# Windowed attention in a two-layer streaming encoder: block-diagonal queries, the sink as a score column, query projections cut in halves

## Chip, cores and metric

One Trainium2 chip, 8 cores, one launch. Core c computes 128 prompt tokens of its own, a halo of 64 before them, the 16 meta tokens and one sample of 16 tokens (224 columns in layer 0, of which 144 go on through layer 1). There is no exchange between the cores, and all read the same weights. The metric is the device time of the slowest core, in microseconds (us).

## The reference, cut to what matters

Layer 0 is an mLSTM mixer and a SwiGLU feed-forward; then one shared K/V projection with rotary keys; layer 1 is the attention below and a feed-forward. All is float32.

```
q = rope(xn @ w_q)                      # 16 heads of 64, 4 for each of 4 K/V heads
# a prompt query of chunk n (64 tokens) sees: 16 meta keys, chunk n-1, chunk n, and a sink
p = softmax([q.k_meta, q.k_local, sink]);  out = p_meta @ v_meta + p_local @ v_local
# a sample query sees: 16 meta keys, 64 cached keys, its own 16 keys, and a sink
y = out @ w_o
```

## The kernel before

Every weight matrix comes as 512 KB blocks (128 x 1024 float32) in one fixed order on SyncE's queue into four `raw` slots. For each block ScalarE writes a rounded high part (`ring_hi`, L389) and VectorE the rest (`ring_lo`, L1149), into a ring of six. `split_to(... + AHEAD)` puts these splits by hand between an engine's other instructions: at group j the block five places ahead is split. VectorE's split of a block waits for ScalarE's, SyncE's load of block i waits for the split of block i-4, and ScalarE's split waits until TensorE has used the block six places back.

A projection group (`group`, with `wide`, L795 and L796) makes 128 output features: for each of 8 input blocks a matmul of the high weights with the high and low inputs side by side (288 columns in layer 1) and one of the low weights with the high inputs (144). Its end raises `used`; ScalarE then takes the first half of the bank (L456) and VectorE adds the second (L1246).

Layer 1's attention works in nine items: eight head pairs (`STEPS` 0 to 7, one for each group `q1` of the query projection) and one for all heads of the sample. The orders on the engines are written out by loops over `N_ATT` = 13 steps:

- TensorE, step i: the group of q pair i; `swap_halves` of pair i-1 for the rotary part (L1032); `values` of item i-4 (L1088, L1089); `scores` of item i-2 (L1052, L1053); `probs_t` of item i-3 (L1072).
- ScalarE, step i: `probs_out` of item i-4 (L632, L633), the exponentials of item i-3 (L615, L624), the first half of q pair i, one `ring_hi` split, the attention output's rounding of item i-4 (L642).
- VectorE, step i: sums and reciprocal of item i-3 (L1589, L1591), second half of q pair i (L1246), sine of pair i-1 (L1541), low part of item i-4's output (L1597), row maxima of item i-2 (L1572, L1579, L1582), one `ring_lo` split (L1149).
- GpSimd, step i: normalising the probabilities of item i-3 (L320), rotary sum of pair i-1 (L720), cosine of pair i (L714).

Scores are computed for each head of a pair by a matmul over that head's 64 rows with all 208 keys; a matmul with 2 rows (`row_hi`, `mask_hi`) first writes the window mask into the bank. Keys outside a query's window go through the exponential as well. The sink is not a column: it enters the maximum and the sum by small VectorE and ScalarE instructions. The sample's item comes eighth (bank 0 and 1) and pair 7 last. The out-projection `o1` (8 groups) starts when all nine items are rounded (`x_lo[5]`). After each `o1` group `residual` adds two halves to h (L1470, L1473), makes the next input's low part (L1154) and splits one block, on VectorE; the first feed-forward group waits for all eight of these.

Before the first q group, TensorE waits for VectorE's sine products of the keys (`ev`, L1541), which have the bank's number in the same counter.

Of the kernel before, what the change touches and what calls it, by code (L numbers as in the profile page):

```python
# [51 lines left out]
SKEYS = CKEYS + TS  # L52
Y_DVE = 5
# [44 lines left out]
STEPS = (0, 1, 2, 3, 4, 5, 6, 8, 7)  # L98
N_ATT = len(STEPS) + 4

NORM_DVE = 6
# [7 lines left out]
def at_step(n):  # L109
    return 0 <= n < len(STEPS)  # L110


def abreast(n):

    return [n] if 0 <= n < len(STEPS) - 2 else [n, n + 1] if n == len(STEPS) - 2 else []


def score_bank(n):

    return 0 if STEPS[n] == 8 else 4  # L120

# [5 lines left out]
          ("sinks", (QH,)), ("sinks_s", (KVH,)), ("m_in", (1,))]  # L129
# [7 lines left out]
MASK_ROW = 32  # L137
# [8 lines left out]
def _build(nc, a, ctx):  # L146
# [11 lines left out]
    def region(start, *tensors):  # L158
# [13 lines left out]
    xb = sb("xb", [P, KD, 2, N0], F32R)  # L172
    xah, xal, xbh, xbl = xa[:, :, 0, :], xa[:, :, 1, :], xb[:, :, 0, :], xb[:, :, 1, :]
# [9 lines left out]
    acc = sb("square_sum", [P, N0])  # L183
# [38 lines left out]
    (q1, k1, vt1, vc, kc, cosr, sinr, ra, rb, rt), f2 = region(  # L222
        f1, ("q1_t", [P, KD, N1], F32), ("k1_t", [P, 2, N0], F32), ("v1_tm", [P, 2, 256], F32), ("v_cache", [P, 256], F32),
        ("k_cache", [P, 2, CKEYS], F32), ("cos_r", [P, N0], F32), ("sin_r", [P, N0], F32), ("rope_a", [P, 2, N0], F32),
        ("rope_b", [P, 2, N0], F32), ("rope_t", [P, 2, N0], F32))
    (sm, pt, qsm, ssm, pts, st, y, msink, mask_hi, row_hi), f3 = region(
        f2, ("probs_b", [P, 2, 2, KEYS], F32), ("probs_t", [P, 2, 512], F32), ("q_sample", [P, 2, 64], F32),
        ("probs_s", [64, KVH, SKEYS], F32), ("probs_s_t", [P, 512], F32), ("softmax_stats", [P, 9, 5, 4], F32),
        ("y", [P, KD, N1], F32), ("minus_sinks", [P, QH + KVH], F32), ("mask_hi", [2, KEYS], F32R), ("row_hi", [2, P], F32R))
# [4 lines left out]
    def field(name, rows=P):  # L234
# [6 lines left out]

    window_mask = small[MASK_ROW:MASK_ROW + OWN // CHUNK, FIELD_AT["sel"][0]:FIELD_AT["sel"][0] + P + KEYS]
# [25 lines left out]
    tabs, rope_sum, swapped, rope_cos, rpe = sem("rope_tables"), sem("rope_sum"), sem("rope_swapped"), sem("rope_cos"), sem("rope_e")  # L268
    half_d, tgd, qd, od, ktc, kl_done = (sem(x) for x in ("half_d", "tg_d", "q_d", "o_d", "kt_copied", "k_local_d"))
    half_n = [0]  # L270
    scd, smx, row_max, sink_d, es_d, ch3, rcp, nrm, ptd, pte, pvd, qsmd, att_c = (sem(x) for x in (
        "score_d", "score_max", "row_max", "sink_d", "exp_sink", "sum_chain", "recip", "normed", "probs_t_d", "probs_t_ev",
        "pv_d", "q_smp", "attn_consts"))
# [40 lines left out]

    def normalise(engine, n, done):

        z = STEPS[n]
        x, w = (sm[:, n % 2], KEYS) if z < 8 else (ssm[:], SKEYS)
        u, r = x.shape[1], x.shape[0]
        engine.tensor_tensor(x, x, st[0:r, z, 4, 0:u].unsqueeze(2).to_broadcast([r, u, w]), ALU.mult).then_inc(done, 1)  # L320

    with nc.Block() as block:
# [3 lines left out]
        def _(sp):  # L326
# [30 lines left out]
            sp.dma_start(kc[:], a["k_cache"]).then_inc(cache_ld, 16)  # L357
            sp.dma_start(vc[0:CKEYS, :], a["v_cache"]).then_inc(cache_ld, 16)
            stream(STREAM_OF[AT["dn0", 0]], STREAM_OF[AT["gu1", 8]])
            sp.wait_ge(ev, G_Q1)  # L360
            sp.wait_ge(rpe, N_KK)
            sp.dma_start(a["k_out"], k1[:]).then_inc(kv_out, 16)
            sp.dma_start(a["v_out"], vt1[0:HT]).then_inc(kv_out, 16)
# [7 lines left out]
            sp.wait_ge(kv_out, 32)  # L371
# [4 lines left out]
        def _(act):  # L376
# [24 lines left out]
            def roots(n, c0):  # L401
                act.wait_ge(stat_done, n + 1)
                act.activation(rms[:, c0:N0], psum[:, 4, c0:N0], ACT.Sqrt, scale=1.0 / D, bias=epsc[:, 0:1])\
                    .then_inc(root, 1 if n in BY_TOKEN else 2)
                if n in BY_TOKEN:
                    act.activation(rmsc[0:HT, :], psum[0:HT, 4, N0:N0 + 2], ACT.Sqrt, scale=1.0 / D, bias=epsc[0:HT, 0:1])\
                        .then_inc(root, 1)
# [186 lines left out]
            def rope_first(n, g, c0, done):  # L594

                if n >= 2:
                    act.wait_ge(rope_cos, n - 1)
                    act.wait_ge(swapped, n - 1)
                first_half(rt[:, n % 2, 0:N0 - c0], done, g % 4, c0)

            split_to(up_to(AT["kk", 1] + AHEAD))
            for j in range(N_KK):
                rope_first(j, G_KK + j, 0, (used, AT["kk", j] + 1))
            roots(2, 0)
            split_to(up_to(AT["vv", 1] + AHEAD))

            def exponentials(n):

                z, bank = STEPS[n], score_bank(n)
                act.wait_ge(row_max, n + 1)  # L610
                if z < 8:
                    if n >= 2:
                        act.wait_ge(ptd, n - 1)
                    for u in range(2):
                        act.activation(sm[:, n % 2, u, :], psum[:, bank + u, 0:KEYS], ACT.Exp, scale=SCORE_SCALE,  # L615
                                       bias=st[:, z, 1, u:u + 1], accum_out=st[:, z, 3, u:u + 1])
                else:
                    for kv in range(KVH):
                        c0 = SKEYS * (kv // 2)
                        act.activation(ssm[:, kv, :], psum[0:64, bank + kv % 2, c0:c0 + SKEYS], ACT.Exp, scale=SCORE_SCALE,  # L620
# [1053 lines left out]
def core_constants(c):  # L1674
# [17 lines left out]
    if first < 0:  # L1692
        near &= key_chunk[None, :] >= 0
# [82 lines left out]
```

## Time and profile before

| | |
|---|---|
| median of three runs | 647.47 us (643.5 to 651.5) |
| the profiled execution | 642.96 us, the slowest core's span 641.1 us |
| spans of the cores | 632.0 to 641.1 us, median of one die 637.0, of the other 637.7 |
| TensorE busy | 601.7 us (94%) in 3955 matmuls |
| VectorE, ScalarE, GpSimd busy | 445.2, 360.6, 74.8 us |
| weights and the rest from memory | 110.25 MB, 176 GB/s over the span |

All rows are of core 6, the slowest. A row of the timeline gives start, time taken, engine, line, operation, output and inputs with shapes, and in brackets the idle time before it with what ended it. Instructions of one engine overlap at their ends, so the distance between starts is what one costs in a dense row of them, and the time taken is what one who waits for it sees. The attention with its query projection lies at 414 to 475 us.

### The profile page before, as it was taken

The page shows a single profiled execution, that of the slowest core. Times are in us where ns is not written, and L with a number is a line of the kernel's source. Part 1 is how long each engine was busy: PE and PEld are TensorE (multiplying, and loading weights), DVE is VectorE, ACT ScalarE, POOL GpSimd, SP SyncE. Part 2 cuts the span into 40 slices and gives each one's busy share as a digit, 9 for nine tenths or more (in the row PEclk, how much of TensorE's full clock was granted, in tenths as well). Part 3 has the DMA queues.
Part 4 walks back from the last instruction along what each step waited for, and adds up shares of the span by engine and source line. Part 5 has one row for each costly group of instructions (what it writes and reads, how often), then busy time and mean ns, then how long its engine had stood idle before and what let it go on. Part 6 is the DMA issues. An engine that isn't in the chain of part 4 may idle for free.

```text
span 641.1 us, 10426 instructions; the slowest of 8 cores (632.0 to 641.1 us)
## 1 busy us (share of the span) xinstructions
PE 601.7 (94%) x3955; PEld 550.5 (86%) x3955; DVE 445.2 (69%) x837; ACT 360.6 (56%) x695; POOL 74.8 (12%) x96
## 2 busy tenths in 40 slices
PE   3899999999998999999999999899989999998994
PEld 3799988877876799999999999787569999998993
DVE  4762898743536786799886677756428888888783
ACT  4466555552243475676665566555438776666562
POOL 0040001400002340000000112233104000000022
PEclk9899999999988999999999999989659999999997
DMA  6975356333320178787786567743107777788760
GB/s 207 289 247 162 99 181 212 132 98 110 122 66 1 43 208 201 222 235 253 205 225 211 158 204 220 219 153 99 65 1 221 247 227 257 244 260 251 253 209 37
DMA packets 31449, 113.02 MB, mean 176 GB/s; under 512 B 3528, under 2 KB 3992, under 8 KB 31400
## 3 DMA queue, kind: packets, MB, share of 16 engines
q1 hardware_dynamic: 31256, 111.84, 56.4%
q8 instruction: 31, 0.51, 0.4%
q10 hardware_dynamic: 144, 0.53, 0.3%
q14 instruction: 18, 0.15, 0.1%
HBM read 110.25 MB, written 2.33 MB: 176 GB/s over the span
## 4 chain that ended last, share of the span: by engine, by line
PE 69%; DVE 14%; DMA 10%; issue 3%; ACT 3%; POOL 0%; SPq 0%; DVEq 0%; ACTq 0%
PE psum L795 28%; PE psum L796 13%; DMA raw<-in_weights 9%; PE psum L751 6%; DVE ring_lo L1149 6%; PE psum L752 6%; PE psum L753 6%; PE psum L1053 2%; PE psum L1072 1%; DMA raw<-in_xt 1%; PE psum L1052 1%; DMA raw<-in_xm 1%; PE psum L1088 1%; DVE hid L1508 0%; DVE gate_n L1246 0%
## 5 line engine op out<-in xcount | busy, mean ns | idle before, releaser
L1149 DVE TENSOR_TENSOR ring_lo<-raw,ring_hi 128x1024 fp32r<-128x1024 f32 x193 | 235.4, 1230 | 45.4 <-ACT ring_hi L389 45.3
L389 ACT ACTIVATE ring_hi<-raw 128x1024 fp32r<-128x1024 f32 x193 | 201.4, 1054 | 108.7 <-DMA raw<-in_weights 64.3
L795 PE MATMUL psum<-xa,ring_hi 128*128 128x448 f32 (+1 forms) x864 | 247.6, 362 | 6.2 <-DVE hid L1246 2.2
L796 PE MATMUL psum<-xa,ring_lo 128*128 128x224 f32 (+1 forms) x864 | 215.4, 249 | 0.0
L795 PEld LDWEIGHTS psum<-xa,ring_hi 128*128 128x128 f32 x864 | 163.3, 189 | 14.6 <-DVE hid L1246 2.5
L796 PEld LDWEIGHTS psum<-xa,ring_lo 128*128 128x128 f32 x864 | 166.3, 193 | 0.0
L795 PE MATMUL psum<-hid_hl,ring_hi 128*128 128x448 f32 (+1 forms) x352 | 100.7, 362 | 2.2 <-DVE hid_hl L1516 1.8
L796 PE MATMUL psum<-hid_hl,ring_lo 128*128 128x224 f32 (+1 forms) x352 | 87.7, 249 | 0.0
L795 PEld LDWEIGHTS psum<-hid_hl,ring_hi 128*128 128x128 f32 x352 | 67.2, 191 | 5.5 <-DVE hid_hl L1516 2.2
L796 PEld LDWEIGHTS psum<-hid_hl,ring_lo 128*128 128x128 f32 x352 | 68.3, 194 | 0.0
L1246 DVE TENSOR_TENSOR gate_n<-gate_n,psum 128x224 f32<-128x224 f32 (+1 forms) x60 | 20.6, 343 | 38.3 <-ACT gate_n L456 37.9
L675 POOL TENSOR_TENSOR square_sum<-square_sum,squares 128x224 f32<-128x224 f32 (+1 forms) x35 | 36.4, 1040 | 89.7 <-ACT squares L396 88.7
L751 PE MATMUL psum<-wk_hi,ring_hi 128*128 128x264 f32 x112 | 33.4, 298 | 13.1 <-DVE wk_lo L1181 9.3
L795 PE MATMUL psum<-xb,ring_hi 128*128 128x448 f32 (+1 forms) x144 | 43.8, 377 | 1.1 <-DVE xb L1597 0.7
L456 ACT ACTIVATE gate_n<-psum 128x224 f32<-128x224 f32 (+1 forms) x60 | 18.9, 315 | 40.0 <-PE psum L796 40.0
L796 PE MATMUL psum<-xb,ring_lo 128*128 128x224 f32 (+1 forms) x144 | 36.9, 256 | 0.0
L673 POOL COPY square_sum<-squares 128x224 f32<-128x224 f32 (+1 forms) x5 | 2.6, 524 | 279.6 <-ACT squares L396 279.6
L751 PEld LDWEIGHTS psum<-wk_hi,ring_hi 128*128 128x128 f32 x112 | 22.3, 199 | 13.8 <-issue 9.3
L752 PE MATMUL psum<-wk_lo,ring_hi 128*128 128x264 f32 x112 | 32.9, 294 | 0.0
L753 PE MATMUL psum<-wk_hi,ring_lo 128*128 128x264 f32 x112 | 32.9, 294 | 0.0
L795 PEld LDWEIGHTS psum<-xb,ring_hi 128*128 128x128 f32 x144 | 28.6, 198 | 3.4 <-DVE xb L1597 1.1
L796 PEld LDWEIGHTS psum<-xb,ring_lo 128*128 128x128 f32 x144 | 29.1, 202 | 0.0
(297 smaller groups left out, 893.3 us busy)
## 6 DMA issues: line engine op xcount, KB each, us to landing
raw<-in_weights SPq DMA_DIRECT2D x184, 512.0 KB, 4.6
x_stats<-in_x_rows SPq DMA_DIRECT2D x7, 512.0 KB, 6.2
raw<-in_xm SPq DMA_DIRECT2D x7, 512.0 KB, 4.7
raw<-in_xt SPq DMA_DIRECT2D x6, 512.0 KB, 6.1
h<-in_h SPq DMA_DIRECT2D x1, 896.0 KB, 9.3
small<-in_small SPq DMA_DIRECT2D x1, 842.5 KB, 5.5
y<-y SPq DMA_DIRECT2D x2, 288.0 KB, 2.3
c_sample<-in_cs_in ACTq DMA_DIRECT2D x1, 514.0 KB, 3.3
```

Of the source, the lines that this page charges most:

```text
L389: act.activation(hi, x, ACT.Copy).then_inc(w_hi, 1)
L456: act.activation(dst, psum[:, bank, 0:N0 - c0], ACT.Copy).then_inc(first_d, 1)
L675: pool.tensor_tensor(acc[:, c0:N0], acc[:, c0:N0], sq[:, j % 2, c0:N0], ALU.add).then_inc(sum_done, 1)
L751: pe.matmul(out, wh, xh, start=first, stop=False)
L752: pe.matmul(out, wh, xl, start=False, stop=False)
L753: return pe.matmul(out, wl, xh, start=False, stop=last)
L795: pe.matmul(out[:, 0:2 * n], hi, x[:, k, :, c0:N0], start=first, stop=False)
L796: return pe.matmul(out[:, 0:n], lo, x[:, k, 0, c0:N0], start=False, stop=last)
L1052: pe.matmul(out, row_hi[:], mask_hi[:], start=True, stop=False)
L1053: m = pe.matmul(out, q1[r, z, 0:OWN], k1[r, b, 0:KEYS], start=False, stop=True)
L1149: dve.tensor_tensor(lo, x, hi.bitcast(F32), ALU.subtract).then_inc(w_lo, 1)
L1246: dve.tensor_tensor(dst, dst, psum[:, bank, n:2 * n], ALU.add).then_inc(done, 1)
```

## The change

- **Scores.** The queries of a pair are stored block-diagonal for each chunk of 64 (`q_diag`, `qb`): columns 0 to 63 hold the first head in rows 0 to 63, columns 64 to 127 the second in rows 64 to 127. One matmul over 128 rows then gives both heads' scores for one chunk's 144 keys (`k_chunks`, `kb`: 128 local and 16 meta); two chunks make two. A matmul with 34 rows (`sink_rows`, `mask_rows`) first writes the sink into column 0 of each chunk and the mask of absent keys. The queries carry the factor -1/8, so the row maximum becomes a minimum and needs no further instruction. The sum of the exponentials holds the sink.
- **Adding the rotary parts of q** moves from GpSimd alone to GpSimd (lower 64 rows) and VectorE (upper), `add_q`, two instructions each.
- **Values.** For each head a matmul over 32 rows (meta keys, `v_meta`), then one over 128 rows for each chunk with 64 columns.
- **Order.** q groups are done in halves of four input blocks, with attention work between; an item runs a step sooner after its q pair than before. Pair 7 comes eighth and the sample last. All `rope_*` waits on `rpe` become waits on `q_low`, `q_high` and `k_add`; bank waits become `q_bank`.
- **The out-projection.** For o1 groups 0 to 3, seven of eight input blocks are multiplied once items 0 to 7 are there, with `values(8)` after the first; the eighth block of all four follows when item 8 is rounded.
- Around it: memsets of the new tiles before layer 0's down projection, K/V copies by chunk, a new input `att_rows` (two more loads), and two more output transfers.

```diff
 # scores, TensorE
-                        pe.matmul(out, row_hi[:], mask_hi[:], start=True, stop=False)
-                        m = pe.matmul(out, q1[r, z, 0:OWN], k1[r, b, 0:KEYS], start=False, stop=True)
+                    pe.matmul(psum[:, score_bank(n), 0:ROWS_M], srow[0:LO_ROW + 2, z, :], mrow[0:LO_ROW + 2, :], start=True, stop=True)
+                    for c in range(2):
+                        m = pe.matmul(x[:, c, 1:], qb[:, z % 4, c, :], kb[:, z // GROUP, c, :], start=False, stop=True,
+                                      skip_group_check=True)
 # scores wait for
+                pe.wait_ge(q_low, i + 1)
+                pe.wait_ge(q_high, i + 1)
 # values, TensorE, for each head u
+                        pe.matmul(out, vm[64:96, hs], p[64:96, 256:512]...[:, :, u, :], start=True, stop=True)
+                        for c in range(2):
+                            m = pe.matmul(out[:, 64 * c:64 * c + 64], v1[:, c, hs], p[:, P * c + 64 * u:P * c + 64 * u + 64], ...)
 # TensorE's order
+            for s in range(N_Q1):
+                q_half(s, 0)
+                if s:
+                    swap_halves(N_KK + s - 1, (G_Q1 + s - 1) % 4, 2 * N1, N1)
+                if s >= 3:
+                    values(s - 3)
+                q_half(s, 1)
+                if s:
+                    scores(s - 1)
+                if s >= 2:
+                    probs_t(s - 2)
+            swap_halves(N_KK + 7, (G_Q1 + 7) % 4, 2 * N1, N1)
+            values(5)
+            probs_t(6)
+            scores(7)
+            scores(8)
+            values(6)
+            probs_t(7)
+            probs_t(8)
+            values(7)
+            pe.wait_ge(x_lo[5], N_ITEM - 1)
+            for j in range(4):
+                ...
+                o_part(j, range(KD - 1))
+                if j == 0:
+                    values(8)
+            pe.wait_ge(x_lo[5], N_ITEM)
+            for j in range(4):
+                o_part(j, (KD - 1,)).then_inc(used, 1)
 # ScalarE's order
+            for i in range(1, N_Q1):
+                rope_first(N_KK + i, G_Q1 + i, OWN0, (used, AT["q1", i] + 1), -SCORE_SCALE)
+                exponentials(i - 1)
+                if i >= 2:
+                    probs_out(i - 2)
+                split_to(up_to(AT["q1", i] + AHEAD))
+                if i >= 2:
+                    attn_round(i - 2)
 # VectorE, before its loop: low_rows is 2 rows x 1280
+            dve.tensor_copy(mrow[0:2, :], arow[0:2, ROWS_S:]).then_inc(att_c, 1)
+            dve.tensor_copy(mrow[LO_ROW:LO_ROW + 2, :], arow[LO_ROW:LO_ROW + 2, ROWS_S:]).then_inc(att_c, 1)
+            dve.tensor_tensor(low_rows, arow[LO_ROW:LO_ROW + 2, 0:ROWS_S], low_rows.bitcast(F32), ALU.subtract).then_inc(att_c, 2)
 # VectorE's order
+            for i in range(N_Q1):
+                rope_halves(N_KK + i, G_Q1 + i, OWN0, -SCORE_SCALE)
+                if i:
+                    maxima(i - 1)
+                split_to(up_to(AT["q1", i] + AHEAD))
+                if i:
+                    sums(i - 1)
+                rope_sine(N_KK + i, (G_Q1 + i) % 4, 2 * N1, OWN0)
+                ...
+                add_q(dve, i, 1, q_high)
+                if i >= 2:
+                    attn_low(i - 2)
 # GpSimd's order
+            for i in range(N_Q1):
+                rope_cosine(N_KK + i, OWN0)
+                if i:
+                    pool.wait_ge(rcp, i)
+                    normalise(pool, i - 1, nrm)
+                ...
+                add_q(pool, i, 0, q_low)
```

## Rows read from the trace of the kernel before

**Rows 1.** Busy time by stretch: stretch, its us, each engine's busy us, granted clock, DMA share
```profile
430.00:440.00 10.00, 10.00 (x73) 7.96 (x72) 6.26 (x18) 6.05 (x21) 4.30 (x9) 1.00 0.40 132
...
460.00:470.00 10.00, 8.27 (x42) 5.24 (x39) 3.74 (x15) 3.97 (x19) 0.00 (x0) 0.50 0.01 2
```
**Rows 2.** Timeline, TensorE: one step, from one q group's start to the next's
```profile
436.09 0.38 PE L795 MATMUL psum<-xa,ring_hi 128*128 128x288 f32 x1
...
438.10 0.45 PE L1032 MATMUL psum<-rope_t,small 128*128 128x144 f32 x2
438.49 0.45 PE L1088 MATMUL psum<-probs_t,v_tm 112*64 112x128 f32 x4
...
439.08 0.36 PE L1052 MATMUL psum<-mask_hi,row_hi 2*128 2x208 f32 x1
439.37 0.62 PE L1053 MATMUL psum<-k_t,q_t 64*128 64x208 f32 x2
...
440.75 0.65 PE L1072 MATMUL psum<-small,probs_b 128*112 128x128 f32 x4
441.16 0.38 PE L795 MATMUL psum<-xa,ring_hi 128*128 128x288 f32 x1
```
**Rows 3.** Timeline, ScalarE, the same step
```profile
436.65 0.37 ACT L633 ACTIVATE probs_t<-psum 96x256 f32<-96x256 f32 x1
436.92 0.43 ACT L615 ACTIVATE probs_b<-psum,softmax_stats 128x208 f32<-128x208 f32 x1
...
437.33 0.43 ACT L615 ACTIVATE probs_b<-psum,softmax_stats 128x208 f32<-128x208 f32 x1
...
438.57 1.05 ACT L389 ACTIVATE ring_hi<-raw 128x1024 fp32r<-128x1024 f32 x1
```
**Rows 4.** Timeline, VectorE, the same step
```profile
435.79 0.59 DVE L1572 TENSOR_REDUCE softmax_stats<-psum 128x2 f32<-128x416 f32 x1 [0.75 <-PE psum L1053]
...
436.69 1.22 DVE L1149 TENSOR_TENSOR ring_lo<-raw,ring_hi 128x1024 fp32r<-128x1024 f32 x1
...
438.17 0.17 DVE L1591 RECIPROCAL softmax_stats<-softmax_stats 128x2 f32<-128x2 f32 x1
...
438.93 0.30 DVE L1541 TENSOR_TENSOR rope_b<-psum,sin_r 128x144 f32<-128x144 f32 x1
```
**Rows 5.** Timeline, GpSimd, the same step
```profile
438.42 0.88 POOL L320 TENSOR_TENSOR probs_b<-probs_b,softmax_stats 128x416 f32<-128x416 f32 x1 [3.23 <-DVE softmax_stats L1591]
439.31 0.49 POOL L720 TENSOR_TENSOR q_t<-rope_a,rope_b 128x144 f32<-128x144 f32 x1
```
**Rows 6.** Timeline: a two-row cast on VectorE, the first q group, the first score
```profile
349.03 0.26 DVE L1522 CAST mask_hi<-small 2x208 fp32r<-2x208 f32 x1
...
416.75 0.40 PE L795 MATMUL psum<-xa,ring_hi 128*128 128x288 f32 x1 [2.05 <-DVE rope_b L1541]
...
424.89 0.36 PE L1052 MATMUL psum<-mask_hi,row_hi 2*128 2x208 f32 x1
```
**Rows 7.** Timeline, TensorE: the seventh item's scores begin
```profile
453.18 0.53 PE L1052 MATMUL psum<-mask_hi,row_hi 2*128 2x208 f32 x1
```
**Rows 8.** Chain of waits: start, us on the chain, what; the last two items' values
```profile
468.84 0.41 PE psum L1095 x2
469.24 0.40 PE psum L1096 x2
...
473.03 0.70 PE psum L1088 x4
```
**Rows 9.** Timeline, VectorE: the first out-projection group is added
```profile
478.81 0.30 DVE L1470 TENSOR_TENSOR h<-h,psum 128x144 f32<-128x144 f32 x1 [3.99 <-PE psum L796]
```
**Rows 10.** Chain of waits: two out-projection groups later
```profile
485.34 0.23 DVE h L1470
...
487.31 0.23 DVE h L1470
```
**Rows 11.** Who waited for whom, 480 to 641 us: total us, times, longest
```profile
ACT ring_hi L389 <- DMA raw<-in_weights: 31.1, 33, 2.6
```

More of the change, by code:

```diff
@@ L313, in first_of_ffn, with score_bank, item_keys, scored @@
         return N_Q + N_O + layer * (N_GU + KD + N_KK + N_Q1)
-    def normalise(engine, n, done):
[L317 to L320, printed above, removed]
+    def score_bank(n):
+        return 4 + n % 2
+    def item_keys(n):
+        return (PKEYS if ITEMS[n] < 8 else SKEYS) + 1
+    def scored(n):
+        return psum[:, score_bank(n), 0:ROWS_M].rearrange("p (c w) -> p c w", c=2)[:, :, 0:item_keys(n)]
+    def normalise(engine, n, done):
+        w = item_keys(n)
+        x = sm[:, n % 2, :, 0:w]
+        engine.tensor_tensor(x, x, st[:, n, 2, :].unsqueeze(2).to_broadcast([P, 2, w]), ALU.mult).then_inc(done, 1)
+    def add_q(engine, i, u, done):
+        n, rows, g = N_KK + i, slice(64 * u, 64 * u + 64), i % GROUP
+        own = lambda x: x[rows, n % 2, 0:OWN].rearrange("p (c t) -> p c t", c=2)
+        engine.tensor_tensor(qb[rows, i % 4, :, 64 * u:64 * u + 64], own(ra), own(rb), ALU.add)
+        engine.tensor_tensor(qsb[rows, i // GROUP, 64 * u + TS * g:64 * u + TS * g + TS], ra[rows, n % 2, OWN:N1], rb[rows, n % 2, OWN:N1],
+                             ALU.add).then_inc(done, 1)
     with nc.Block() as block:
@@ new lines, in q_half @@
+            def q_half(i, b):
+                hi, lo = blocks(AT["q1", i], P)
+                if b == 0:
+                    q_bank(i)
+                    ready(AT["q1", i])
+                for k in range(4 * b, 4 * b + 4):
+                    if i == 0:
+                        pe.wait_ge(x_lo[4], k + 1)
+                    m = wide(psum[:, (G_Q1 + i) % 4, :], hi[:, k, :], lo[:, k, :], xa, k, OWN0, k == 0, k == KD - 1)
+                if b == 1:
+                    m.then_inc(used, 1)
@@ L1077, in probs_t @@
                 m.then_inc(ptd, 1)
             def values(n):
[L1080 removed]
+                z, p = ITEMS[n], pt[:, n % 2, :]
                 pe.wait_ge(pte, 2 * n + 2)
+                if n == 0:
+                    pe.wait_ge(v1_act, 3)
                 if n:
                     pe.wait_ge(x_lo[5], n)
[L1084 to L1085 removed]
+                for u in range(2):
+                    out = psum[64 * u:64 * u + 64, 7, 0:P]
+                    if z < 8:
@@ L1098, in values @@
-                m.then_inc(pvd, 1)
-            for i in range(N_ATT):
-                if i < N_Q1:
-                    group(G_Q1 + i, AT["q1", i], xa, 4 if i == 0 else None, OWN0)
-                if 0 <= i - 1 < N_Q1:
-                    swap_halves(N_KK + i - 1, (G_Q1 + i - 1) % 4, 2 * N1, N1)
-                if at_step(i - 4):
-                    values(i - 4)
-                for n in abreast(i - 2)[0:1]:
-                    scores(n)
-                if at_step(i - 3):
-                    probs_t(i - 3)
-                for n in abreast(i - 2)[1:]:
-                    scores(n)
@@ L1763, with all_keys, all_values @@
     tokens = [o["y"].transpose(2, 1, 0).reshape(N1, D) for o in r]
-    keys = [o["k_out"].transpose(2, 1, 0).reshape(N0, KVH, HD) for o in r]
-    values = [o["v_out"].transpose(1, 0, 2).reshape(N0, KVH, HD) for o in r]
+    def all_keys(o):
+        k, new = o["k_out"], o["k_smp"]
+        own = [k[:, :, 0, LOCAL:PKEYS], k[:, :, 0, 0:LOCAL], k[:, :, 1, 0:CHUNK], new]
+        return np.concatenate(own, axis=2).transpose(2, 1, 0).reshape(N0, KVH, HD)
+    def all_values(o):
+        v, new = o["v_out"], o["v_smp"]
+        return np.concatenate([new[TS:], v[:, 0], v[0:CHUNK, 1], new[0:TS]]).reshape(N0, KVH, HD)
+    keys, values = [all_keys(o) for o in r], [all_values(o) for o in r]
     state = lambda o: o.transpose(1, 0, 2)[None]
```

425 lines of the change are left out of this document (216 added, 209 removed).

## The prediction, made before the kernel was run

> **What bounds the kernel now.** I read the busy time by stretch first. In the query stage TensorE is busy for all of its 10 us at full clock, VectorE for 6.3 and ScalarE for 6.1; thirty us later, in the same attention, the granted clock is 0.50 (the 1.2 of 1.2 and 2.4 GHz), though TensorE still counts as busy for 8.3 of 10 us, and the weight loads stand still [rows 1]. Then the timeline of one step. A step is 441.16 - 436.09 = 5.07 us: 2.0 of projection, 0.39 swap, 0.59 values, 1.67 scores, 0.41 transposes, with no wait in it [rows 2]. So TensorE sets the step; the item's other work, on three engines [rows 3 to 5], lies beside it, because each item has two to four steps to get through. Scores of the first item start at 424.89 [rows 6], of the seventh at 453.18 [rows 7]; the first out-projection group is done at 478.81 [rows 9]. From there VectorE gives the pace, 487.31 - 485.34 = 1.97 us a group [rows 10], and after that weights and TensorE run about level, with ScalarE often waiting for a load [rows 11]. A shift of the release at 478.81 therefore goes through to the end: loads restart there as well.
>
> **The parts on TensorE.** *Scores*: for each head a mask matmul (439.37 - 439.08 = 0.29) and two passes over 64 rows, 1.67 in all, become one mask matmul and four passes of 144 columns over 128 rows. A pass like that costs 0.39 / 2 = 0.19 at most (the swap, same shape [rows 2]); I take 0.16, so 0.29 + 4 x 0.16 = 0.9. Bounds: 0.7 to 1.67. Saved: 0.75 an item. *Values*: 0.59 for eight instructions means that the two heads' matmuls run abreast. New are, for each head, a 32-row matmul of 128 columns and two 128-row matmuls of 64. The nearest row with 16 and 80 rows by turns is the sample's item: 0.41 + 0.40 for each of four heads, 3.2 us in all, where a pair's four first matmuls of twice the columns take 0.70 together, both at half clock [rows 8]. They no longer run abreast. At full clock (mask matmuls last 0.36 there and 0.53 at half [rows 2, 7], columns alone would give a half; 0.57 lies between) I get 2 heads x 3 matmuls x 0.4 x 0.57 = 1.35. Bounds: 0.6 to 1.6. Lost: 0.75 an item.
> The Trainium skill (TensorEngine Tiling (Array Packing), Key Properties) says that a change of tiling mode drains TensorE, and it speaks against these values: each head goes from 32 rows to 128 and back. The trace agrees, as the sample's turns cost their full length each [rows 8]. Were there no drain, values would stay near 0.6.
> *Transposes*: two of 128 columns and two of 32 in place of four; 0.41 now, I take 0.65, bounds 0.4 to 0.75. TensorE's own work in a step is then 2.0 + 0.3 + 1.35 + 0.9 + 0.65 = 5.2 us: nothing is won there, and nothing much lost.
>
> **The step becomes a loop through four engines.** This is what decides. Before, splits stood at the end of ScalarE's and VectorE's step and an item's parts two steps apart. Now, in one step i: scores of item i-1 (TensorE); its minimum (VectorE); its exponentials, then `probs_out` of item i-2, then the split's high part (all ScalarE); the low part, which waits for that high part (VectorE); only behind it the reciprocal of item i-1; normalising item i-1 (GpSimd), and behind it, on GpSimd, `add_q` of pair i, for which the next scores wait. Every link is an in-order queue or a semaphore. In us, from start to what the next one sees:
> - scores 0.9 and 0.12 until the end is seen: 1.02
> - minimum of 290 elements: 0.59 for 416 [rows 4], so 0.46
> - two exponentials of 145: 437.33 - 436.92 = 0.41 for 208 [rows 3], so 0.36 each: 0.72
> - two copies of probabilities: 436.92 - 436.65 = 0.27 each [rows 3]: 0.54
> - high part 1.05 [rows 3]; low part 1.15 until the next starts (1.22 taken [rows 4])
> - reciprocal 0.17 [rows 4]
> - normalising 288 elements on GpSimd: 0.88 for 416 and 0.49 for 144 [rows 5] give 0.70, of which 0.68 before the next
> - `add_q` on GpSimd: 128 elements 0.47 and 16 elements 0.31: 0.78
> - five handovers of 0.05 (438.42 follows 438.17 + 0.17 by 0.08 [rows 4, 5]): 0.25
>
> Sum: 1.02 + 0.46 + 0.72 + 0.54 + 1.05 + 1.15 + 0.17 + 0.68 + 0.78 + 0.25 = 6.82 us a step against 5.07. TensorE does its 5.2 us and stands 1.5 us before the scores. The first such step has no `probs_out`: 6.3. The sine product (0.30 [rows 4]) and VectorE's `add_q` lie beside GpSimd's part.
>
> **The sum**, each stretch against its counterpart:
> - *Up to the first scores*: TensorE's wait of 2.05 us for the key sines goes [rows 6]. But VectorE now has, ahead of its first q work, three key and value pieces more, two mask copies and a subtraction over 1280 elements. 208 elements in two rows took 0.26 [rows 6]; a two-input instruction of 1024 takes 1.22 [rows 4], so 1.5 for 1280 and some 3.7 for all, where 0.9 stands now. The second q group's swap waits for that, about 4 us, and the first scores come at about 424.2 to 425 again. I take 0 (bounds -2 and +2). ScalarE's two roundings of 1280 elements (about 2.5 us, at 1.05 for 1024 [rows 3]) lie ahead of keys that are late anyway by less; the memsets (3140 elements in all, about 3 us on VectorE at the pace of that row) lie in the down projection of layer 0 with five blocks split ahead. The cover gone, each would cost its length.
> - *First to seventh scores*: 453.18 - 424.89 = 28.3 now; 6.3 + 5 x 6.82 = 40.4 then: **+12.1**.
> - *Seventh scores to the first release*: 478.81 - 453.18 = 25.6 now, nearly all at half clock. Then: one more turn of the loop until item 6 is normalised (6.1), transposes 0.65, two scores 1.8, and values, transposes and copies in turn until item 7 is rounded, 5.9: 14.4; seven eighths of four groups, 4 x 7 x 0.25 = 6.9, with values 1.35; the first last part 0.25. That is 22.9 at full clock. With all of it at half clock (x 1.75 on TensorE's part) 29.8. The half clock starts before in a stretch without a q group; the new steps hold 1.5 us of standing still, so I expect it at least as soon, and back once the o groups run. I take 27: **+1.4**.
> - *Release to the first feed-forward group*: four groups end at once, but VectorE still does eight at 1.97 [rows 10], as now. The filler shortens nothing here: **+0.5** for the last rows.
> - *Outputs*: two more transfers and 0.1 MB in the stretch where loads set the pace: **+0.3**.
>
> Total +14.3 us, on the profiled execution 642.96 + 14.3 = 657.3. That execution lies 4.5 below the median of the runs, 647.47; on the median it is 661.8, and I say 661.
>
> **Rivals.**
> 1. *TensorE sets the step as before* (the loop is shorter than my sum, as when the splits' blocks are there sooner): 5.2 against 5.07 and the same tail give +1 to +6, 649 to 653. For it: TensorE has been the bound for 28 us in a row [rows 2]. Against it: the low part's place between minimum and reciprocal is in the code.
> 2. *Faster*: the scores' saving counts in full, values run abreast still (0.6), the wait of 2.05 goes, and the half-filled out-projection keeps the full clock in the tail. Steps of 4.6 give -2.8, the start -2, a tail of 17 us -8.6: 634. It decides if the loop is under 4.6 us. The tail's half clock [rows 1] speaks for it; the loop above, and that four groups now release nothing until all are nearly done, against.
> 3. *Slower still*: the clock falls in every step, since TensorE now stands 1.5 us of 6.8 beside transposes and narrow matmuls. Its 5.2 us become 9 at 1.2 GHz, and if only half of the steps go so, +7 more: 668 to 678. For it: half clock came in a stretch where TensorE was busy for eight tenths [rows 1].
>
> Chances: forecast (652 to 668) 0.58, first rival 0.17, second 0.10, third 0.15. Range 648 to 674: it leaves out the second rival and the far part of the third. Two per cent, 13 us, is about what a measurement of this kernel can tell from no change; my forecast lies at that edge. Slower by more: a little over half of the forecast's chance and the third rival, 0.47; faster by more: half of the second, 0.05; between: 0.48.
>
> **What would show it.** In the profile after: starts of successive score matmuls 6.8 us apart; TensorE idle before the 34-row matmul with GpSimd's q tile as releaser; VectorE's low part between its minimum and its reciprocal; values of 1.3 us; the swap of pair 0 held by VectorE; the first h addition about 13.5 us later than now, with the same distance from there to the end. Steps near 5.2 without idle time would make the forecast wrong, and so would a tail at full clock.

## The result, and the profile after

The changed kernel takes 678.04 us (675.68 to 681.58, four runs) against 645.63 (643.5 to 651.5, four runs) in the same comparison. The ratio is 1.044, 95% interval 1.039 to 1.050: 29 us slower by the ratio, 32 by the medians. The ratios here and below are taken from executions in which neither die lags behind at a lower clock, the medians from all. 661 was forecast, in a range of 648 to 674, so the time lies outside the range. The sign of the forecast's sum was right, its size (+14.3) was less than half of what came.

One sentence ahead of the prediction needs mending: "Pair 7 comes eighth and the sample last" is wrong. The sample's item is the eighth and pair 7 the last, as before the change; the orders quoted in the diff are right.

The profiled execution took 676.96 us. Spans and clocks by core:

```profile
core 3: 675.0 us, clock 0.927
...
core 6: 667.1 us, clock 0.954
...
die 0 (median of its cores): 672.1 us, clock 0.935
die 1 (median of its cores): 667.8 us, clock 0.955
```

Core 6 is the one that the rows of before are from, so the rows below are core 6's too, unless another is named. To see where the time went, each core's trace is cut at the same events: the first swap of the keys' halves, the first scores, the seventh scores, the first addition to h after the out-projection (the first release), and the end. Means over the eight cores, in us, worked out from the starts of those instructions:

| stretch | before | after | difference | forecast |
|---|---|---|---|---|
| start to the keys' swap | 412.9 | 415.3 | +2.4 | 0 |
| keys' swap to first scores | 9.8 | 11.6 | +1.8 | 0 |
| first to seventh scores | 28.3 | 44.7 | +16.4 | +12.1 |
| seventh scores to first release | 24.6 | 34.7 | +10.1 | +1.4 |
| first release to the end | 161.3 | 162.5 | +1.2 | +0.8 |

Two rows hold most of it: the loop, somewhat larger than forecast, and the tail between the seventh scores and the release, where 1.4 stood and 10.1 came.

**One step of the loop.** Timeline of the step from 439.63 to 446.62. First TensorE; a row is start, time taken, engine, line, operation, output and inputs, and in brackets the idle time before it and what ended it:

```profile
439.63 0.36 PE L1107 MATMUL psum<-mask_rows,sink_rows 34*128 34x292 f32 x1 [1.18 <-POOL q_sample L327]
439.93 0.76 PE L1109 MATMUL psum<-k_chunks,q_diag 128*128 128x144 f32 x4
440.52 0.60 PE L1125 MATMUL psum<-small,probs_b 128*128 128x128 f32 x4
440.88 0.38 PE L827 MATMUL psum<-xa,ring_hi 128*128 128x288 f32 x1
...
442.78 0.43 PE L1140 MATMUL psum<-probs_t,v_meta 32*64 32x128 f32 x2 [0.43 <-ACT probs_t L646]
...
444.24 0.40 PE L827 MATMUL psum<-xa,ring_hi 128*128 128x288 f32 x1
...
446.62 0.37 PE L1107 MATMUL psum<-mask_rows,sink_rows 34*128 34x292 f32 x1 [1.18 <-POOL q_sample L327]
```

Then VectorE, ScalarE and GpSimd in the same step:

```profile
440.72 0.46 DVE L1654 TENSOR_REDUCE softmax_stats<-psum 128x2 f32<-128x290 f32 x1 [0.80 <-PE psum L1109]
443.84 1.23 DVE L1223 TENSOR_TENSOR ring_lo<-raw,ring_hi 128x1024 fp32r<-128x1024 f32 x1 [2.65 <-ACT ring_hi L402]
444.98 0.16 DVE L1659 RECIPROCAL softmax_stats<-softmax_stats 128x2 f32<-128x2 f32 x1
...
441.22 0.38 ACT L636 ACTIVATE probs_b<-psum,softmax_stats 128x145 f32<-128x145 f32 x1 [2.35 <-DVE softmax_stats L1654]
...
441.95 0.38 ACT L645 ACTIVATE probs_t<-psum 128x256 f32<-128x256 f32 x1
442.35 0.37 ACT L646 ACTIVATE probs_t<-psum 32x256 f32<-32x256 f32 x1
442.75 1.06 ACT L402 ACTIVATE ring_hi<-raw 128x1024 fp32r<-128x1024 f32 x1
...
445.22 0.67 POOL L320 TENSOR_TENSOR probs_b<-probs_b,softmax_stats 128x290 f32<-128x290 f32 x1 [4.72 <-DVE softmax_stats L1659]
445.84 0.50 POOL L326 TENSOR_TENSOR q_diag<-rope_a,rope_b 64x128 f32<-64x128 f32 x1
446.31 0.21 POOL L327 TENSOR_TENSOR q_sample<-rope_a,rope_b 64x16 f32<-64x16 f32 x1
```

Read the starts as a relay: scores 439.63, minimum 440.72, exponentials 441.22, copies 441.95, high part 442.75, low part 443.84, reciprocal 444.98, normalising 445.22, queries added 445.84, next scores 446.62. Each starts when the one before has handed over. VectorE stands still for 2.65 us ahead of the low part with the reciprocal queued behind it, GpSimd for 4.72, TensorE for 1.18 before its scores. A step is 6.99 us where it was 5.07 [rows 2]. The page of the whole kernel has the same wait in one line (idle 62.5 us before the low parts of all blocks):

```profile
L1223 DVE TENSOR_TENSOR ring_lo<-raw,ring_hi 128x1024 fp32r<-128x1024 f32 x193 | 235.7, 1233 | 62.5 <-ACT ring_hi L402 62.5
```

**The clock.** Busy time by stretch: us, each engine's busy us, granted clock, DMA share, GB/s. First three stretches of core 6, then one of core 3:

```profile
455.00:465.00 10.00, 7.97 (x60) 6.33 (x60) 3.82 (x10) 5.65 (x16) 1.79 (x4) 1.00 0.15 52
474.00:484.00 10.00, 9.04 (x34) 5.95 (x35) 2.82 (x10) 3.38 (x13) 0.50 (x2) 0.50 0.16 54
490.00:500.00 10.00, 10.00 (x45) 8.95 (x46) 0.29 (x1) 1.23 (x2) 0.00 (x0) 0.50 0.00 0
...
430.00:440.00 10.00, 8.92 (x38) 7.41 (x37) 4.84 (x11) 3.44 (x9) 2.01 (x5) 0.50 0.17 52
```

Core 6 goes through its steps at 1.00, all but the first (0.50 in 425 to 430), and falls to 0.50 (1.2 of 1.2 and 2.4 GHz) at 472.6, after the seventh scores; it is back at 499.9. Core 3 is at 0.50 in the steps themselves. Steps last 6.99 at full clock and 7.8 or 9.4 where the clock is low: 42 us from the first to the seventh scores on cores 2, 4, 5 and 6, 48 to 50 on cores 1, 3 and 7.

**The tail.** Timeline of TensorE and VectorE, from the seventh scores to the release:

```profile
467.60 0.37 PE L1107 MATMUL psum<-mask_rows,sink_rows 34*128 34x292 f32 x1 [1.17 <-POOL q_sample L327]
...
470.75 0.43 PE L1140 MATMUL psum<-probs_t,v_meta 32*64 32x128 f32 x2 [1.41 <-ACT probs_t L646]
...
473.92 1.12 PE L1125 MATMUL psum<-small,probs_b 128*128 128x128 f32 x4 [1.63 <-POOL probs_b L320]
...
478.85 0.69 PE L1140 MATMUL psum<-probs_t,v_meta 32*64 32x128 f32 x2
...
488.36 0.61 PE L827 MATMUL psum<-xb,ring_hi 128*128 128x288 f32 x1 [0.69 <-DVE xb L1667]
...
491.74 0.68 PE L1140 MATMUL psum<-probs_t,v_meta 32*64 32x128 f32 x2
...
502.48 0.30 DVE L1547 TENSOR_TENSOR h<-h,psum 128x144 f32<-128x144 f32 x1 [7.57 <-PE psum L828]
```

The first out-projection matmul of the kernel before, core 6:

```profile
474.87 0.61 PE L795 MATMUL psum<-xb,ring_hi 128*128 128x288 f32 x1 [0.71 <-DVE xb L1597]
```

From the first out-projection matmul to the first release it takes 502.48 - 488.36 = 14.1 us, where it took 478.81 - 474.87 = 3.9 before [rows 9]. The part ahead of it, from the seventh scores, takes 488.36 - 467.60 = 20.8. In the 14.1 us TensorE never waits; it does all of four groups and the last values, and up to 499.9 at half clock.

### The profile page after: what moved, and what is told of

The parts are those of the page before. It is cut to its first block and busy times, and to the rows that moved or that the text cites. A ratio compares the mean times of both kernels' runs of the same rounds, so it can differ in the third digit from the quotient of the medians.

```text
span 675.0 us, 10465 instructions; the slowest of 8 cores (658.5 to 675.0 us)
## 1 busy us (share of the span) xinstructions
PE 625.1 (93%) x3965; PEld 572.7 (85%) x3965; DVE 452.7 (67%) x829; ACT 364.9 (54%) x689; POOL 81.8 (12%) x108
## 5 line engine op out<-in xcount | busy, mean ns | idle before, releaser
L1223 DVE TENSOR_TENSOR ring_lo<-raw,ring_hi 128x1024 fp32r<-128x1024 f32 x193 | 235.7, 1233 | 62.5 <-ACT ring_hi L402 62.5
L827 PE MATMUL psum<-xa,ring_hi 128*128 128x448 f32 (+1 forms) x864 | 257.5, 373 | 7.3 <-DVE xa L1228 4.0
L828 PE MATMUL psum<-xa,ring_lo 128*128 128x224 f32 (+1 forms) x864 | 218.7, 253 | 0.0
L827 PEld LDWEIGHTS psum<-xa,ring_hi 128*128 128x128 f32 x864 | 169.2, 196 | 16.0 <-DVE xa L1228 4.8
L828 PEld LDWEIGHTS psum<-xa,ring_lo 128*128 128x128 f32 x864 | 172.4, 200 | 0.0
L698 POOL TENSOR_TENSOR square_sum<-square_sum,squares 128x224 f32<-128x224 f32 (+1 forms) x35 | 39.7, 1134 | 86.7 <-ACT squares L409 85.7
L828 PEld LDWEIGHTS psum<-xb,ring_lo 128*128 128x128 f32 x144 | 29.8, 207 | 0.0
```

Source lines behind the costliest of these rows:

```text
L698: pool.tensor_tensor(acc[:, c0:N0], acc[:, c0:N0], sq[:, j % 2, c0:N0], ALU.add).then_inc(sum_done, 1)
L827: pe.matmul(out[:, 0:2 * n], hi, x[:, k, :, c0:N0], start=first, stop=False)
L828: return pe.matmul(out[:, 0:n], lo, x[:, k, 0, c0:N0], start=False, stop=last)
L1223: dve.tensor_tensor(lo, x, hi.bitcast(F32), ALU.subtract).then_inc(w_lo, 1)
```

## The experiments

The same cut, means over eight cores, for every kernel that ran. The front of the kernel up to the keys' swap is left out, since its means varied between 412.9 and 418.9 us, and between 412.9 and 418.2 where its code is the same; ratios are against runs of the kernel before in the same comparison. Its median was 645.4 us beside e1 to e4, 650.3 beside e5 to e8 and 657.0 beside e9 to e11, so times of different comparisons are set against each other by their ratios alone.

| kernel | swap to first scores | first to seventh | to first release | release to end | ratio, 95% interval |
|---|---|---|---|---|---|
| before | 9.8 | 28.3 | 24.6 | 161.3 | 1 |
| after | 11.6 | 44.7 | 34.7 | 162.5 | 1.044 (1.039 to 1.050) |
| e1 low part last | 11.6 | 35.2 | 31.8 | 162.0 | 1.027 (1.024 to 1.031) |
| e2 values in pairs | 11.6 | 44.3 | 30.6 | 162.4 | 1.038 (1.034 to 1.041) |
| e3 out-projection whole | 11.6 | 45.7 | 28.2 | 163.3 | 1.041 (1.037 to 1.045) |
| e4 rows early | 7.4 | 46.4 | 35.3 | 163.1 | 1.043 (1.040 to 1.046) |
| e5 = e1 + e2 | 11.6 | 31.2 | 25.3 | 161.5 | 1.011 (1.004 to 1.019) |
| e6 = e1 + e2 + e3 + e4 | 6.9 | 30.5 | 19.6 | 162.2 | 0.992 (0.987 to 0.996) |
| e8 = e1 + e2 + e4 | 6.9 | 30.2 | 25.5 | 160.9 | 1.006 (1.001 to 1.010) |
| e9 = e8, one group early | 6.8 | 29.6 | 19.5 | 164.3 | 0.994 (0.990 to 0.997) |
| e10 = after, one group early | 11.5 | 43.7 | 28.4 | 163.3 | 1.034 (1.029 to 1.040) |
| e7 = before, four groups early | 9.8 | 28.3 | 28.9 | 162.0 | 1.005 (1.001 to 1.009) |
| e11 = before, one group early | 10.0 | 28.3 | 23.4 | 163.2 | 0.999 (0.994 to 1.003) |

**e1_split_last: the low part out of the loop.** VectorE's split moves from between minimum and reciprocal to behind `add_q`.

```
                     maxima(i - 1)
-                split_to(up_to(AT["q1", i] + AHEAD))
-                if i:
                     sums(i - 1)
                 ...
                 add_q(dve, i, 1, q_high)
+                split_to(up_to(AT["q1", i] + AHEAD))
```

> Only VectorE's low part of the weight block moves, from between the minimum and the reciprocal to behind VectorE's add_q. Theory L (the step is a loop: scores, minimum, exponentials, probability copies, high part, low part, reciprocal, normalising, add_q, scores): the copies 0.54, the high part 1.05 and the low part 1.15 leave the loop, 7.0 - 2.7 = 4.3 us, so TensorE's own 5.4 us sets the step; six steps give back 9.7 us, and cores that fell to half clock in the steps more: 678 becomes 663 to 667. Rival T (the step is long because TensorE's own work grew and its clock fell): step stays 7.0, time 676 to 680.

Measured: 662.16 us. TensorE's timeline, two steps:

```profile
437.01 0.39 PE L1107 MATMUL psum<-mask_rows,sink_rows 34*128 34x292 f32 x1
...
440.18 0.43 PE L1140 MATMUL psum<-probs_t,v_meta 32*64 32x128 f32 x2 [0.42 <-ACT probs_t L646]
...
442.78 0.39 PE L1107 MATMUL psum<-mask_rows,sink_rows 34*128 34x292 f32 x1
```

No idle time is left before the scores, and a step is 442.78 - 437.01 = 5.77. The 5.4 that I gave for TensorE's own work was near: 5.35 and the wait of 0.42 before the values, which I had not counted. The time is just under the 663 to 667 given. So one queue position was worth 1.2 us a step at full clock. The half clock in the steps went with it, apart from the start: 35.2 - 44.7 = -9.5 us over six steps, of which 6 x 1.22 = 7.3 is the loop and 2.2 the clock. Another 2.9 came back in the tail.

**e2_values_pairs: both heads' matmuls over 32 rows, then those over 128.** The sample's item is reordered likewise.

```
-                for u in range(2):
-                    ... matmul over vm (32 rows), then two over v1 (128 rows)
+                    for u in range(2):
+                        ... matmul over vm (32 rows)
+                    for c in range(2):
+                        for u in range(2):
+                            ... matmul over v1 (128 rows)
```

> Only the order within values changes: both heads' 32-row matmuls first, then both heads' 128-row ones, so that heads run abreast and the tiling mode changes once instead of three times; the sample's values likewise. Both theories: values fall from 1.46 to about 0.8 us. Theory L: the step stays at 7.0 us, TensorE only waits 0.65 longer before the scores; the tail gains 3 to 4 us: 674. Rival T (TensorE's work sets the step): the step falls to 6.3 us, 8 x 0.65 plus the tail: 669.

Measured: 669.22 us. TensorE, core 2, where the clock was full up to the last of these rows:

```profile
440.30 0.36 PE L1107 MATMUL psum<-mask_rows,sink_rows 34*128 34x292 f32 x1 [1.49 <-POOL q_sample L327]
...
443.44 0.43 PE L1140 MATMUL psum<-probs_t,v_meta 32*64 32x128 f32 x4 [0.43 <-ACT probs_t L646]
443.81 0.45 PE L1144 MATMUL psum<-probs_t,v_chunks 128*64 128x64 f32 x8
444.19 0.40 PE L827 MATMUL psum<-xa,ring_hi 128*128 128x288 f32 x1
...
447.29 0.58 PE L1107 MATMUL psum<-mask_rows,sink_rows 34*128 34x292 f32 x1 [1.89 <-POOL q_sample L327]
```

Twelve matmuls take 444.19 - 443.44 = 0.75 us where the changed kernel needs 444.24 - 442.78 = 1.46, but the step stays 6.99: the time moved into the wait before the scores (1.18 became 1.89). In the loop, as the loop theory had it, TensorE's work is worth nothing. The total is the 669 that the rival gave, but not by its mechanism, as the step did not shorten. The loop theory's 674 was too high, though the 3 to 4 us that it gave the tail, where TensorE is waited for, came (4.1). It is made of the values themselves, at half clock on core 6: 1.25 us in place of 2.47 for each of the last two pairs' items, and 1.2 in place of 3.2 for the sample's, whose matmuls over 80 and 16 rows stood by turns. The ratios, 1.038 against 1.044, are 4 to 5 us apart and the medians 9.

**e3_o_whole: the four early groups undone.** `values(8)` and the wait for all nine items come first, then each group whole.

> The four out-projection groups begun early are undone: values(8) follows values(7), then eight whole groups. Theory R (what counts is the first group's end, since VectorE's eight residual steps at 1.97 us start there, and four groups in parts hold it back): from the first o1 matmul to VectorE's first h addition 4 us instead of 14, the addition itself comes 6 to 8 us earlier, and the wait for the eight inputs with its half clock goes: 678 becomes 668 to 671. Rival F (the filler pays, as TensorE works during the last pair): 681 to 684.

Measured: 670.29 us. The first release, VectorE, core 3 of this kernel:

```profile
492.08 0.30 DVE L1543 TENSOR_TENSOR h<-h,psum 128x144 f32<-128x144 f32 x1 [3.99 <-PE psum L828]
```

The wait is the 3.99 of the kernel before [rows 9] again, and the stretch from the seventh scores to the release is 28.2 instead of 34.7. The filler cost 6.5 us there. The time lies in the range of theory R, but the ratio, 1.041 against 1.044, does not tell e3 from the changed kernel (the intervals overlap), and the stretches before and behind took 1.0 and 0.8 us more; that the gain reaches the total is shown by e6 and e8 below.

**e4_rows_early: rounding of the sink and mask rows before layer 0's down projection.**

> The roundings of the sink and mask rows (two on ScalarE, three on VectorE) move ahead of layer 0's down projection. Theory P (VectorE's work ahead of its first q addition holds the first q swap for 5.2 us and lowers the clock there): the swap's wait falls to 2 us or less, first scores 3 to 4 us earlier after the first q group, less half clock at that place: 678 becomes 673 to 675. Rival: the wait is for the key and value pieces that stay there; under 1 us.

Measured: 672.43 us. In the changed kernel TensorE and VectorE show why:

```profile
423.17 0.85 PE L1065 MATMUL psum<-rope_t,small 128*128 128x144 f32 x2 [5.25 <-DVE rope_t L1612]
...
421.30 1.47 DVE L1649 TENSOR_TENSOR sink_rows<-att_rows,sink_rows 2x1280 fp32r<-2x1280 f32 x1
422.80 0.31 DVE L1612 SCALAR_TENSOR_TENSOR rope_t<-psum,rope_t 128x144 f32<-128x144 f32 x1
```

The first q pair's second half waits behind three small preparations, and TensorE 5.25 us for it. Moved away, the first scores come 4.2 us sooner; the stretch behind took 1.7 more (44.7 became 46.4), with half clock in some steps on seven cores, where it had been on four. The total, ratio 1.043 against 1.044, shows no gain. That the clock took it back is likely and not shown: in e3 and e10, whose steps are the changed kernel's, the same stretch took 45.7 and 43.7.

**e5_split_values: e1 and e2 together.**

> The changed kernel with two edits together: the low part of the split behind add_q (as e1_split_last) and the 32-row matmuls of both heads ahead of the 128-row ones (as e2_values_pairs). With the loop of engines broken, TensorE is what sets the step (5.77 us in e1, values 1.46 of it), so a saving in values that was worth nothing in the step of e2 (7.0 before and after) must now come out in full: values took 1.24 in e2, steps 5.55 on cores at full clock, six steps 1.3 us, and another 1 us in the stretch to the first h addition. Theory 'TensorE now sets the step': 658 to 661 us. Rival 'the wait ahead of the values takes what they give back' (in e1 they wait 0.43 for the transposed tile): steps stay 5.77, 661 to 663 us.

Measured: 654.55 us, ratio 1.011. TensorE, core 2:

```profile
442.69 0.45 PE L1144 MATMUL psum<-probs_t,v_chunks 128*64 128x64 f32 x8
444.21 0.39 PE L1107 MATMUL psum<-mask_rows,sink_rows 34*128 34x292 f32 x1
...
449.25 0.39 PE L1107 MATMUL psum<-mask_rows,sink_rows 34*128 34x292 f32 x1
```

A step is 5.04: all 0.72 us of the values came out, which were worth nothing in e2. The theory "TensorE sets the step" held, but the time is below what it gave. The steps gave 4.0 us (35.2 to 31.2) and not 1.3, in the main because I had taken the values from a row at half clock (1.24) and not 0.75; the tail gave 6.5 (31.8 to 25.3) where I had put 1.

**e6_all_whole: e1 to e4 together.** Left of the change are block-diagonal scores, the sink as a column, the halved q groups, and with them the rest of the new order and `add_q` on two engines.

> Four edits of the changed kernel together: low part behind add_q, values in pairs, roundings of sink and mask rows ahead of the down projection of layer 0, and the four early out-projection groups undone. What is left of the change are the block-diagonal scores, the sink as a column, the queries split in halves. If the pieces add (e1 -15.9, e2's tail and step some -3, e3 -7.7, e4 -4 at its start without the half clock that e4 then met), 678.0 - 15.9 - 3 - 7.7 - 4 = 647 us, range 645 to 651, about the kernel before. Rival 'one cause stands behind several' (the late release and the half clock of the tail come from the long steps, so e1's gain and e3's are partly the same): 652 to 657 us.

Measured: 645.6 us beside 650.27 for the kernel before, ratio 0.992 (0.987 to 0.996): under 1% faster than the kernel before, and the lowest ratio here, with e9's interval overlapping. I had summed to about the kernel before (647); by the ratio the pieces add to some 7 us more. Against before, first scores come 2.9 us sooner, six steps take 2.2 longer, and the tail is 5.0 shorter.

**e8_all_early: e6 with the four early groups kept. e7_before_early_o: the kernel before with those four groups alone.** In e7 `values(8)` moves behind the first seven eighths of the first group, as in the change.

> As e6_all_whole, but with the four early out-projection groups kept. Theory 'the early start holds the release back': 6 to 8 us above e6, first out-projection matmul to first h addition 13 us against 4. Rival 'with the loop broken and the values shorter the clock stands full in that stretch, and the filler costs nothing': within 2 us of e6, first out-projection matmul to first h addition 8 us or less.

> The kernel before with one part of the change alone: the first seven eighths of four out-projection groups ahead of the values of the last pair's item, their last eighths behind it. Theory 'the early start holds the release back' (all four weight blocks come free only when the fourth last eighth is done, and what TensorE does ahead of that runs at half clock): first h addition 5 to 8 us later, 650 to 654 us. Rival 'it costs only behind slow steps; here, where the last item comes early, the filler pays': 643 to 646 us.

Measured: e8 653.01 us, ratio 1.006, above e6 by 7.4 us in the medians, by 9 in the ratios and by 5.9 in the stretch to the release (25.0 against 18.8 on cores 0 to 3 alone). From the first out-projection matmul to the first release e8 takes 12.7 us and e6 3.9. e7 took 652.61 us, ratio 1.005, and 4.3 more in the stretch. The direction is the same in both, so the filler delays the release with a long loop, with a short one and without any; e7's price is under the range I gave, in the stretch (5 to 8) and by its ratio in the total (3 us). First release of e7, core 6, VectorE:

```profile
481.93 0.30 DVE L1484 TENSOR_TENSOR h<-h,psum 128x144 f32<-128x144 f32 x1 [7.02 <-PE psum L796]
```

**e9, e10, e11: only the first group begun early**, on e8, on the changed kernel and on the kernel before. This separates starting early from releasing late.

```
             for j in range(4):                      # after
-                o_part(j, range(KD - 1))            # four groups, 7 of 8 blocks
+            o_part(0, range(KD - 1))                # group 0 alone
             values(8)
+            o_part(0, (KD - 1,)).then_inc(used, 1)  # groups 1 to 3 whole, behind it
```

> As e6_all_whole and e8_all_early, with only the first of the four out-projection groups begun ahead of the last item's values; the other three run whole behind it, so the first release waits for one last eighth and not for four groups. Seventh scores to first h addition took 19.5 us in e6 and 25.5 in e8 (means of eight cores). Theory 'the release behind four groups is the cost': the early group lies in waits of e6 (some 2 us there), 17 to 19.5 us, time 0 to 2 us under e6, 0.987 to 0.992 of the kernel before. Rival 'beginning early costs by itself, by what it does to clock or order': one group of four costs a quarter of e8's 6 us, 21 us in that stretch, time 0.994 of the kernel before.

> The changed kernel with one edit: only the first out-projection group is begun early. Undoing all four gave 670.3 against 678.0. Theory 'the release behind four groups is the cost': seventh scores to first h addition 26 to 28 us (34.8 in the changed kernel, 28.1 in e3_o_whole), 668 to 670 us. Rival 'beginning early costs by itself': a quarter of 7.7 comes back, 672 us.

> The kernel before with only the first out-projection group begun early. Four of them cost 4.4 us there (e7_before_early_o: seventh scores to first h addition 29.0 against 24.6). Theory 'the release behind four groups is the cost': 23 to 24.6 us in that stretch, ratio to the kernel before 0.997 to 1.000. Rival 'beginning early costs by itself': 25.7 us, ratio 1.002.

Measured to the first release: e9 19.5 against 25.5 with four; e10 28.4 against 34.7; e11 23.4 against 28.9. The rival that a start ahead of the last values costs by itself gave 21 for e9 and 25.7 for e11, and no figure for this stretch of e10. In all three the price up to the release goes away although one group is still begun early. So what costs is that nothing is released until seven eighths of four groups are done; whether the banks that VectorE waits for or the weight blocks weigh more in it, the runs do not separate. The totals are weaker evidence. e10 took 681.96 us beside 657.0, ratio 1.034 (1.029 to 1.040): on the 645.6 of the changed kernel's comparison that is 667.6, just under the theory's 668 to 670 and below the rival's 672. e11 (655.55 us, 0.999) lies in the theory's range, and the rival's 1.002 is within its interval too. e9 (654.12 us) has the 0.994 that the rival gave; the interval also holds the upper part of the theory's 0.987 to 0.992, and it is no better than e6. VectorE in e9, core 1, shows why the early group buys nothing at the end:

```profile
465.12 0.30 DVE L1555 TENSOR_TENSOR h<-h,psum 128x144 f32<-128x144 f32 x1 [0.82 <-PE psum L829]
...
468.61 0.30 DVE L1555 TENSOR_TENSOR h<-h,psum 128x144 f32<-128x144 f32 x1 [1.71 <-PE psum L829]
470.58 0.30 DVE L1555 TENSOR_TENSOR h<-h,psum 128x144 f32<-128x144 f32 x1
```

The first group is released at once, the second 3.5 us later since it runs whole behind it, and only then comes VectorE's pace of 1.97. Up to the eighth matmul of the first feed-forward group, counted from the seventh scores, e9 takes 37.0 us and e6 35.8.

## Why the prediction was right or wrong

- **What bounds the kernel** was read rightly: TensorE set the step of 5.07, and the change put a loop of four engines in its place.
- **The loop**: right to within 0.2 us. 6.82 was forecast, 6.99 measured. Against my terms: scores to minimum 1.09 (1.02), minimum 0.50 (0.46), exponentials 0.73 (0.72), copies 0.80 (0.54), high part 1.09 (1.05), low part 1.14 (1.15), reciprocal and handover 0.24 (0.17), normalising 0.62 (0.68), queries 0.78 (0.78). The miss is in the copies, which take 0.40 each and not 0.27; the five handovers of 0.05 that I added lie in the measured distances. e1 shows it by intervention: the low part moved, and the wait before the scores is gone.
- **First to seventh scores**: +12.1 forecast, +13.6 on the four cores at full clock (41.9 or 42.0 against 28.3), +16.4 in the mean, +20 to +22 on cores 1, 3 and 7. The first 1.5 are the copies and that the first step was no shorter (6.95 and not 6.3): it began at a clock of 0.50 with TensorE busy throughout. The rest is my third rival, which I had held to be a separate case at 0.15: half clock in the steps came beside the forecast, not in place of it, and the slowest core sets the metric. Its price was about right (9 us a step forecast, 9.4 and 7.8 measured). The 678 us lie at the upper end of what it gave, 668 to 678, but that is luck in part: the steps made 4.3 us of the miss, and the tail below made more. e1 and e5, whose steps hold no wait before the scores, show low clock in the first steps alone.
- **Seventh scores to the first release, +1.4: this is the step that failed.** It is mis-sized by 8.7 of the 17.6 us that the sum is short. I had 22.9 us for it at full clock and took 27; it took 34.9 on core 6 and 34.7 in the mean. Both parts of the sum were short.
  - Up to the first out-projection matmul I had 14.4 and it took 20.8. The turn of the loop was right (6.3, forecast 6.1). Behind it the clock was 0.50: transposes 1.04 (0.65), the scores of two items 3.9 (1.8, 474.96 to 478.85), the rest up to the rounding of item 7 9.5 (5.9).
  - From there to the release I had 8.5 (four groups, values and the last part) and it took 14.1, since I expected the clock back once the out-projection groups run. On core 6 it was back 11.5 us after the first of them, 2.6 us before the release.
  - My upper end of 29.8 was no bound: 29.8 - 22.9 = 6.9 at a factor of 1.75 scales only 9.2 of the 22.9 us, and so leaves most of the 14.4 at full clock.
  - What the four early groups replace I did not price, though I named it against the second rival: before, the release came one group (3.9 us) after the first out-projection matmul, and now it comes after four. e3 gives 6.5 of it back and e10, which keeps one early group, 6.3. Of the rest e1 gives 2.9 and e2 4.1, both together 9.4; with both, the sample's two pieces of scores start 0.63 us apart on four cores, where they were 1.05 apart at half clock.
- **Release to the first feed-forward group**: the rule that I used (VectorE still does eight groups at 1.97) held, and from it I should have seen that the release must come early: what ends last behind it is VectorE's eight groups, which cannot start before it. The seventh scores to the eighth matmul of the first feed-forward group are 40.5 us before, 50.0 in the changed kernel, 44.4 in e3 and 46.0 in e10.
- **Up to the first scores**: 0 forecast, bounds -2 and +2, +1.8 measured. TensorE's wait for the key sines went as forecast (2.0 us), so the preparations on VectorE cost 3.8 against the 2.8 that I had put (3.7 where 0.9 stood). The memsets come to 2852 elements and not 3140, on which nothing hangs. e4 shows that the preparations, and not the keys, are what the swap waited for.
- **Start to the keys' swap**: +2.4, forecast 0. No run here separates it from the scatter of that part, in which executions of the same code differ by as much; it stays open.
- **Parts on TensorE**: scores 0.89 (0.9 forecast, 439.63 to 440.52). Transposes 0.36 (0.65): too high. Values 1.46 (1.35), inside the bounds. I had put that down to runs of the two heads that no longer lie abreast. The Trainium skill (TensorEngine Tiling (Array Packing), Key Properties) says that a change of tiling mode drains TensorE. By that rule, the trace agrees: with the same twelve matmuls and one change from 32 to 128 rows in place of two, they take 0.75. The runs don't tell the drain from the missing overlap, as e2 changed both. The prediction looked only at whether the values would be slow, and not at an order in which they would not be.
- **Rivals**: that TensorE sets the step fell for the kernel as changed, and is the case once the low part is moved (e1, e5). The second, faster, rival needed a loop under 4.6 us and a tail of 17; e6, with a step of 5.05 and a tail of 19.6, is the nearest that any run came, and it is 0.8% faster.

## What to carry to other kernels

Work begun early must not hold back the first result that the next engine lives on: count from the start of the filler to the first release, not only the idle time that it fills. When an order written by hand is changed, follow one item round through every queue, as the place of one 1.1 us split between two halves of the softmax decided 1.2 us in each step; and sum the clock's cost on top of a new wait, not as another case, since the slowest core is the metric. A saving on an engine is worth nothing in a step while a loop sets the pace, and all of it afterwards (0.72 us: e2 and e5).

## What the runs showed of the hardware

- Four matmuls over 32 rows and eight over 128 (as the profile counts them), each with 64 output columns, take 0.75 us when both heads' equal shapes stand together and 1.46 when they alternate head by head (full clock).
- The four transposes of an item, two into 128 rows and two into 32, take 0.36 us to the next matmul's start; before, four into 112 and 96 rows took 0.41 [rows 2].
- A copy on ScalarE of 256 columns takes 0.40 until the next starts, for 32 rows as for 128.
- The same program at the same step is at full clock on some cores and at half on others, where the steps hold a wait of 1.2 us (42 us for six steps on cores 2, 4, 5 and 6, 48 to 50 on cores 1, 3 and 7); and after the tail's waits the clock was 0.50 in a stretch in which TensorE was busy for 10.00 of 10 us.
